# Another order for the three products of each k tile in a split-float32 decoder step

### Which function is being tuned?

```python
def conformer_conv(x, prev, w_in, b_in, w_dw, b_dw, g_n, b_n, w_out, b_out):
    a, gate = jnp.split(x @ w_in + b_in, 2, axis=-1)
    u = a * jax.nn.sigmoid(gate)
    u, new_prev = causal_dwconv(u, prev, w_dw, b_dw)
    u = jax.nn.silu(layer_norm(u, g_n, b_n))
    return u @ w_out + b_out, new_prev

def conv_ffn(x, prev, w_up, w_dw, b_dw, w_down):
    g, v = jnp.split(x @ w_up, 2, axis=-1)
    g, new_prev = causal_dwconv(g, prev, w_dw, b_dw)
    return (jax.nn.gelu(g, approximate=False) * v) @ w_down, new_prev
...
            q = (x @ b_w_q[j]).reshape(n, t, N_HEADS, HEAD_DIM)
            mix = sink_window_attention(q, k_ext, v_ext, key_valid, b_sinks[j]) @ b_w_o[j]
```

### What was edited?

The second and the third product of each k tile change places, in both functions. The first product, `start` and `stop` flags by position, the waits and the signal stay where they are. The sum in PSUM takes the same three products in another order.

```diff
@@ project_chunk
                     out = acc[par_][:, 0:width]
                     first, last = k == 0, k == 2 * p.kt - 1
                     pe.matmul(out, wh, hi[:, k, 0:width], start=first, stop=False)
-                    pe.matmul(out, wh, lo[:, k, 0:width], start=False, stop=False)
-                    mm = pe.matmul(out, wl, hi[:, k, 0:width], start=False, stop=last)
+                    pe.matmul(out, wl, hi[:, k, 0:width], start=False, stop=False)
+                    mm = pe.matmul(out, wh, lo[:, k, 0:width], start=False, stop=last)
                 mm.then_inc(multiplied, 1)
@@ project_first_pair
                             pe.matmul(out, wh, hi[:, k, :], start=(k == 0), stop=False)
-                            pe.matmul(out, wh, lo[:, k, :], start=False, stop=False)
-                            mm = pe.matmul(out, wl, hi[:, k, :], start=False, stop=(k == KD - 1))
+                            pe.matmul(out, wl, hi[:, k, :], start=False, stop=False)
+                            mm = pe.matmul(out, wh, lo[:, k, :], start=False, stop=(k == KD - 1))
```

### What did one profiled run look like?

One profiled execution on the slowest core, in us unless ns is written; L12 is line 12 of the kernel. 1 busy time (PEld: TensorE's weight loads), 2 busy tenths in 40 slices (PEclk: granted clock), 3 DMA queues, 4 the chain that ended last, 5 costly groups with the idle time before them and its releaser, 6 DMA issues.

```text
span 2644.1 us, 48624 instructions
## 1 busy us (share of the span) xinstructions
PE 2572.4 (97%) x17350; PEld 2527.3 (96%) x17350; DVE 1589.6 (60%) x2456; ACT 1178.4 (45%) x2009; POOL 177.3 (7%) x180
## 2 busy tenths in 40 slices
PE   8999799999999999999999999999999999999996
PEld 7999699999999999999998889999999999999996
DVE  7999867744433444455568886885444334454555
ACT  6887645534332343443345554554333223433333
POOL 3777000000000000000000000000000000000000
PEclk9999899999999999999999999999999999999998
DMA  8444243444444344445452223444445434444542
GB/s 274 145 138 135 87 154 131 140 157 145 160 164 146 129 148 150 151 155 171 146 169 96 96 72 129 165 138 149 148 153 175 147 124 150 151 143 156 174 144 80
DMA packets 119823, 382.57 MB, mean 145 GB/s; under 512 B 30000, under 2 KB 30384, under 8 KB 119600
## 3 DMA queue, kind: packets, MB, share of 16 engines
q1 hardware_dynamic: 99936, 373.27, 41.9%
q0 software_dynamic: 1136, 6.25, 0.8%
q10 hardware_dynamic: 18688, 2.21, 0.6%
HBM read 375.39 MB, written 8.27 MB: 145 GB/s over the span
## 4 chain that ended last, share of the span: by engine, by line
PE 82%; DVE 9%; issue 5%; ACT 1%; DMA 1%; DVEq 1%; POOL 0%; ACTq 0%; SPq 0%; POOLq 0%
PE acc L408 26%; PE acc L410 26%; PE acc L409 26%; DVE w_lo L1179 2%; DVE sc L1370 2%; DMA w_raw<-in_w_in 1%; POOL prods L354 0%; ACT w_hi L757 0%; PE pt L530 0%; PE acc L434 0%; DVEq L1369 0%; PE acc L436 0%; PE acc L435 0%; DVE acc L1565 0%; DVE xr L1414 0%
## 5 line engine op out<-in xcount | busy, mean ns | idle before, releaser
L408 PE MATMUL acc<-xh,w_hi 128*128 128x320 f32 (+1 forms) x3648 | 1132.8, 311 | 10.0 <-DVE w_lo L1179 5.6
L410 PE MATMUL acc<-xh,w_lo 128*128 128x320 f32 (+1 forms) x3648 | 1130.9, 310 | 0.0
L409 PE MATMUL acc<-xl,w_hi 128*128 128x320 f32 (+1 forms) x3648 | 1126.2, 309 | 0.0
L757 ACT CAST w_hi<-w_raw 128x1024 fp32r<-128x1024 f32 (+2 forms) x680 | 704.5, 1072 | 516.9 <-PE acc L410 499.5
L1179 DVE TENSOR_TENSOR w_lo<-w_raw,w_hi 128x1024 fp32r<-128x1024 f32 (+2 forms) x680 | 835.2, 1268 | 157.0 <-ACT w_hi L757 157.0
L408 PEld LDWEIGHTS acc<-xh,w_hi 128*128 128x128 f32 x3648 | 686.4, 188 | 25.5 <-DVE w_lo L1179 12.1
L410 PEld LDWEIGHTS acc<-xh,w_lo 128*128 128x128 f32 x3648 | 688.0, 189 | 0.0
L409 PEld LDWEIGHTS acc<-xl,w_hi 128*128 128x128 f32 x3648 | 686.1, 188 | 0.5
L408 PE MATMUL acc<-h_split,w_hi 128*128 128x320 f32 x1408 | 435.3, 309 | 0.0
L409 PE MATMUL acc<-h_split,w_hi 128*128 128x320 f32 x1408 | 434.4, 309 | 0.0
L410 PE MATMUL acc<-h_split,w_lo 128*128 128x320 f32 x1408 | 434.4, 308 | 0.0
(11 more groups left out here) (213 smaller groups left out, 1786.4 us busy)
## 6 DMA issues: line engine op xcount, KB each, us to landing
w_raw<-in_up SPq DMA_DIRECT2D x352, 512.0 KB, 4.0
w_raw<-in_down SPq DMA_DIRECT2D x128, 704.0 KB, 4.7
w_raw<-in_w_in SPq DMA_DIRECT2D x64, 512.0 KB, 5.6
w_raw<-in_w_out SPq DMA_DIRECT2D x32, 512.0 KB, 4.0
w_raw<-in_w_q SPq DMA_DIRECT2D x32, 512.0 KB, 4.0
w_raw<-in_w_o SPq DMA_DIRECT2D x64, 256.0 KB, 2.8
w_raw<-in_w_kv SPq DMA_DIRECT2D x8, 512.0 KB, 4.5
out_y<-xr SPq DMA_DIRECT2D x4, 640.0 KB, 3.0
```

The source lines that it names most:

```text
L408: pe.matmul(out, wh, hi[:, k, 0:width], start=first, stop=False)
L409: pe.matmul(out, wh, lo[:, k, 0:width], start=False, stop=False)
L410: mm = pe.matmul(out, wl, hi[:, k, 0:width], start=False, stop=last)
L757: act.copy(w_hi[:, slot, 0:n], w_raw[:, slot, 0:n]).then_inc(hi_ready, 1)
```

### How fast was the old version?

| | before |
|---|---|
| median of three runs | 2641.92 us |
| time of the profiled execution | 2645.89 us |
| its span in the profile | 2644.1 us |
| mean granted TensorE clock | 0.993 of full speed |
| PE (TensorE matmul) busy | 2572.4 us, 97%, 17350 instructions |
| PEld (TensorE weight load) busy | 2527.3 us, 96%, 17350 instructions |
| DVE (VectorE) busy | 1589.6 us, 60% |
| ACT (ScalarE) busy | 1178.4 us, 45% |
| DMA | 382.57 MB, mean 145 GB/s |
| chain that ended last, TensorE's share | 82%: L408, L409 and L410 26% each |

### What was expected?

The prediction took TensorE, busy 97% of the span, to bound the kernel; with the triple's pace, weight loads and waits unchanged, its terms summed to zero, giving 2642.0 us, with a range of 2638.0 to 2647.0 us from the scatter of runs.

### Faster or slower?

The edit hardly moved the run time (+0.49%).

The kernel became slower: 2656.67 us (five runs, 2655.92 to 2657.62) against 2644.8 us (five runs, 2641.31 to 2646.12), a ratio of 1.0049 with a 95% interval of 1.0038 to 1.006. That is 11.9 us by the medians.

The account below looks back on a forecast made before the run.

Parts of the forecast that it names:

- The step that failed: In a down projection thirteen triples start 5.72 us apart, 0.440 us each; the new order was expected to take 0.440 us again.
- sharing weights between neighbours saves nothing: The old order's pair with the same weights is no cheaper within 0.01 us; repeated weights are loaded again, hidden under matmuls.
- no wait would move: The wait for low weights stays before the chunk's first product, 9.8 us in all; the signal stays on the last product.
- The rival that the prediction named: Cycles between neighbours, hidden by rounding: 5568 triples at 2 ns, 11.1 us, so 2653 us; chances 0.07 slower, 0.05 faster.
- three starts rounded to 0.01 us: In a down projection, old order: starts of neighbouring products stand 0.15, 0.14 and 0.15 us apart, shared weights no cheaper.

### Why was the prediction wrong?

**The forecast was no change, 2642.0 us within 2638.0 to 2647.0; measured were 2656.67 against 2644.8 us.** The main cause: in the phases that read the activations from `xh` and `xl`, a triple (the three products of one k tile) takes 443.67 ns in the new order and 439.27 ns in the old one, 14.6 us over their 3328 triples of 320 columns. With the changes of the other phases (together -0.7 us) and 4.0 us that TensorE's waits gave back, this comes to 9.9 of the 10.0 us between the two profiled executions. It takes longer because the new order reads the activation tiles in another succession of start addresses (high, high, low instead of high, low, high), and the low tile stands 80.5 times 256 bytes from the high one. With `xl` moved by 128 bytes, so that this distance is a whole number of 256 bytes, both orders take 441.37 ns a triple and 2650.71 and 2650.14 us. With rows of 1344 bytes and a whole distance, both take 439.3 and 439.2 ns and 2645.18 and 2646.53 us.

**The step that failed was to take one phase for all.** The prediction read 0.440 us a triple from a down projection and expected it everywhere after the change; it looked for a price of the order only in the weights, and put the succession in which the activations are read at nothing without a reason. Measured, that succession cost 4.40 ns a triple where `xh` and `xl` are read. That phase reads `h_split`, where every tile starts at the same place within 256 bytes; its triple is 439.99 ns before and after, but it holds only 1408 of some 5568 triples. In the up projections the trace of before, rounded to 0.01 us, shows starts 0.14 and 0.15 us apart as in the down projections; to the nanosecond it has single products of 141 to 155 ns whose pattern repeats from group to group: a pace that depends on which tile is read after which is one that an order can change.

**That sharing weights between neighbours saves nothing was right.** A third order (low weights by high activations, high by high, high weights by low activations), in which two neighbours share their weights again, took 2656.62 us and 443.68 ns a triple, the same as the new order. The loads stayed as many and as long (3648 of 188 to 189 ns for each line that reads `xh` or `xl`).

**That no wait would move was nearly right.** No wait of TensorE grew by more than 0.2 us; those for the low weights and for the first activations shrank, and four waits together gave back 4.0 us. That they shrank because the slower TensorE came later to them fits, but is not shown.

**The rival that the prediction named had the right size by luck, and the wrong reason.** It put 2 ns on each of 5568 triples, from a lost pair with shared weights, and came to 2653 us. The measured 13.9 us before the waits are 2.5 ns per triple, but spread as +4.40 ns where `xh` and `xl` are read with 320 columns, 0 in the down projections and -2.16 ns where `ux` is read. What spoke against it in the prediction were three starts rounded to 0.01 us that looked alike; a difference of 1 ns per triple, 5.6 us in all, is below that rounding and already leads out of the range, whose upper end stood 5 us above the forecast.

**Measured pace and the Trainium skill.** The Trainium skill, "TensorE: Matmul & The Clock Gate", section "Back-to-back issue gap", gives the distance between two isolated matmuls as N/2.4 + 2.5 ns for N columns, and says that in a stream of load and matmul pairs both set the spacing, with about 81 ns measured at 128 columns and 131 ns at 512. For 320 columns an estimate by that formula is 135.8 ns; the trace here, of a stream, has 146.7 ns where the tiles lie evenly, and 141 to 155 ns where they don't, and the measurement decides.

**What stays open.** The runs show that the succession of start addresses bears on the pace, and that for products of 320 columns 256 bytes is a period that fits every layout tried. They show as well that it isn't all: where the same tiles were read with 322 columns, the change of order cost 0.87 ns a triple instead of 4.40, and with rows of 1344 bytes the same order took 438.33 ns a triple in one stretch of an up projection and 439.99 ns in a later one. They don't show why a given succession costs what it does, and no rule was found that would give the 439.27, 441.37 and 443.67 ns beforehand.

### What carries over to other kernels?

When TensorE is busy throughout, count its products in a full stretch of each phase that reads from another tile, and compare the phases; a pace read in one of them need not hold for the next. Before judging a new order of matmuls, note where the streamed tiles start in a partition: where all of them start at the same place within 256 bytes, as in these down projections, the order was free, and where they don't, a reorder that neither adds nor removes anything moved the time by 0.5% (and in `ux`, which lies just as unevenly, it gained 2.16 ns a triple). One nanosecond per triple was 5.6 us here, so take the mean over a whole phase, not the distance between two rounded starts.

### What did the runs show of the hardware that was not expected?

The distance between back-to-back float32r products of 320 columns depends on where the streamed activations start: 146.7 ns on average in `h_split`, where all tiles start at the same place within 256 bytes, and from 141 to 155 ns by the k tile in `xh` and `xl`, whose tiles step by 1288 bytes. Some successions are faster than the even one, so that uneven tiles (439.27 ns a triple) beat the aligned ones (439.99 ns) in the old order. Starts at multiples of 64 bytes did not make the pace even (436 to 444 ns a triple), with a pattern that repeats every 5376 bytes, 21 times 256; and it was another pattern in an earlier stretch of the same run (435 to 444 ns, 438.33 ns on average against 439.99 ns). Which weights are loaded, and in which order, made no difference that the records show: two orders that read the activations alike and the weights differently took 443.67 and 443.68 ns a triple.

The Trainium skill, "SBUF — State Buffer", section "Operand start alignment", lets a float32 operand start at any multiple of 4 bytes, and says that this is about legality and that its runs timed nothing. Every start here is such a multiple, and TensorE's pace still depended on the start: with `xl` 128 bytes further on, the old order took 441.37 ns a triple instead of 439.27, and the new order 441.37 instead of 443.67.
